# Modulation products moved from TensorE's matrix-vector products to VectorE's running sums

**Trace summary.** One profiled execution on the slowest core, in us unless ns is written; L12 is line 12 of the kernel. 1 busy time (PEld: TensorE's weight loads), 2 busy tenths in 40 slices (PEclk: granted clock), 3 DMA queues, 4 the chain that ended last, 5 costly groups with the idle time before them and its releaser, 6 DMA issues.

```text
span 2638.3 us, 35322 instructions
## 1 busy us (share of the span) xinstructions
PE 2471.1 (94%) x14874; PEld 2015.9 (76%) x14874; DVE 1157.7 (44%) x1937; ACT 977.9 (37%) x1537; POOL 224.6 (9%) x79
## 2 busy tenths in 40 slices
PE   7999999998869999999999999989999977988997
PEld 4777777896647888877777887569987855767997
DVE  3323234234644333334223334845554576642654
ACT  4221223343233322223222223654444544554543
POOL 0000000000020000000000002120003452123000
PEclk8999999999969999999999999989999988999998
DMA  7445442317621223223445332124642201113452
GB/s 270 188 149 221 167 152 96 111 66 287 238 98 64 102 82 126 74 96 113 184 168 201 136 107 86 51 80 153 204 156 86 90 9 46 53 49 112 153 197 83
DMA packets 52495, 336.62 MB, mean 128 GB/s; under 512 B 5616, under 2 KB 7664, under 8 KB 19952
## 3 DMA queue, kind: packets, MB, share of 16 engines
q1 hardware_dynamic: 52336, 334.35, 35.5%
HBM read 333.28 MB, written 1.05 MB: 127 GB/s over the span
## 4 chain that ended last, share of the span: by engine, by line
PE 84%; DVE 8%; ACT 4%; issue 3%; DMA 1%; DVEq 0%; SPq 0%; POOL 0%; ACTq 0%
PE bank L1425 83%; PE bank L1434 2%; DVE temp L1941 1%; DVE column L2214 1%; ACT w_hi L1754 0%; DMA raw<-ada 0%; DMA h<-tokens 0%; DVE temp L2230 0%; DVE l_q L2205 0%; ACT n_hi L1797 0%; DVE w_lo L1953 0%; DVE h L2254 0%; DVE temp L2201 0%; DMA raw<-even_out 0%; DVE e_tile L2115 0%
## 5 line engine op out<-in xcount | busy, mean ns | idle before, releaser
L1425 PE MATMUL bank<-n_hi,w_hi 128*128 128x512 f32 (+1 forms) x2312 | 818.9, 354 | 27.8 <-issue 12.1
L1425 PE MATMUL bank<-n_hi,w_lo 128*128 128x512 f32 (+1 forms) x2312 | 809.6, 350 | 0.0
L1425 PE MATMUL bank<-n_lo,w_hi 128*128 128x512 f32 (+1 forms) x2312 | 809.6, 350 | 0.0
L1953 DVE TENSOR_TENSOR w_lo<-raw,w_hi 128x2048 fp32r<-128x2048 f32 (+2 forms) x204 | 412.4, 2024 | 587.9 <-ACT w_hi L1754 587.9
L1754 ACT ACTIVATE w_hi<-raw 128x2048 fp32r<-128x2048 f32 (+3 forms) x247 | 419.0, 1698 | 504.1 <-DMA raw<-ffn_in 201.9
L1425 PEld LDWEIGHTS bank<-n_hi,w_hi 128*128 128x128 f32 x2312 | 446.0, 193 | 92.9 <-issue 23.5
L1425 PEld LDWEIGHTS bank<-n_hi,w_lo 128*128 128x128 f32 x2312 | 445.2, 193 | 55.8
L1425 PEld LDWEIGHTS bank<-n_lo,w_hi 128*128 128x128 f32 x2312 | 446.2, 193 | 53.0
L2381 POOL TENSOR_TENSOR w_lo<-raw,w_hi 128x2048 fp32r<-128x2048 f32 (+2 forms) x43 | 176.9, 4120 | 2150.3 <-ACT w_hi L1754 2150.3
L1425 PE MATMUL bank<-a_hi,w_hi 128*128 128x512 f32 (+1 forms) x880 | 307.9, 350 | 0.0
L1425 PE MATMUL bank<-a_hi,w_lo 128*128 128x512 f32 (+1 forms) x880 | 305.3, 347 | 0.0
(11 more groups left out here) (313 smaller groups left out, 2458.6 us busy)
## 6 DMA issues: line engine op xcount, KB each, us to landing
raw<-ffn_in SPq DMA_DIRECT2D x88, 1024.0 KB, 5.5
raw<-ada SPq DMA_DIRECT2D x72, 1024.0 KB, 5.0
raw<-ffn_out SPq DMA_DIRECT2D x32, 768.0 KB, 4.2
raw<-mod SPq DMA_DIRECT2D x24, 1024.0 KB, 4.9
raw<-up SPq DMA_DIRECT2D x22, 1024.0 KB, 4.8
raw<-ffn_out SPq DMA_DIRECT2D x32, 640.0 KB, 3.9
raw<-even_in SPq DMA_DIRECT2D x12, 1024.0 KB, 4.8
raw<-mix_out SPq DMA_DIRECT2D x8, 1024.0 KB, 4.7
```

The source lines that it names most:

```text
L1425: return pe.e.matmul(out, lhs, rhs, start=start, stop=stop, skip_group_check=True)
L1953: tt_(out, raw, hi.bitcast(F32), ALU.subtract).then_inc(*up("w_lo", i))
```

**Timings so far.**

| what | value |
|---|---|
| median of 3 runs | 2639.38 us |
| the profiled execution's own time, and its span | 2640.1 us, 2638.3 us |
| busy: TensorE, VectorE, ScalarE, GpSimd | 2471.1, 1157.7, 977.9, 224.6 us |
| chain that ended last: TensorE, VectorE, ScalarE | 84%, 8%, 4% |
| stretch 66 to 132 us (first feed-forward stage, with modulation) | TensorE busy 66.00, VectorE 21.64 us |
| stretch 990 to 1056 us (second stage, without) | TensorE busy 66.00 us in 293 matmuls, VectorE 22.96 us |
| stretch 660 to 726 us (scan, with modulation) | TensorE busy 54.48, VectorE 39.63 us, 239 GB/s |
| modulation weights loaded | 72 + 24 chunks of 1024 KB |

**Reference program.**

```python
def _modulation(s, w, b):                 # s (B, 1024), w (1024, 9 * 1024)
    m = s @ w + b
    return m.reshape(s.shape[0], N_MOD, 1, D_MODEL)

for layer in range(DEPTH):                # DEPTH = 2
    mod = _modulation(silu(c), ada_w[layer], ada_b[layer])
    modc = _modulation(silu(c_ctx), ada_w[layer], ada_b[layer])
    ...                                   # _swiglu, mixer, _swiglu, each with three of the nine sections
# the third block does the same with w_mod (1024, 6 * 1024)
```

**Modification.** All but the first two sections of layer 0 (`rows_now`, which stay as they were) are now computed from chunks of another layout: 512 columns of 4 row tiles. VectorE multiplies each 128x512 row tile by a per-partition scalar and adds it to an accumulator, once for each of the two vectors: 8 operations a chunk (`mod_part`). Once a section of 4 chunks TensorE sums the four accumulators over the partitions by products with ones (`mod_total`), ScalarE copies the row, TensorE turns it (4 transposes) and VectorE adds the bias. The chunk's `raw` buffer is free after the last of its 8 operations. Layer 1's chunks are no longer taken in the scan: four are placed before projections of the mixer, the others in the feed-forward stage after it. In the outward half of a stage a chunk comes with the first of each pair of dense chunks (and with both of the first pair).

```diff
-    def interleave(self, items, every=1, side=0):
+    def interleave(self, items, every=1):
...
-            self.side_step(side)
             active = [x for x in active if next(x, "ended") != "ended"]
...
     def side_step(self, n=1):
         for _ in range(n):
+            self.move_sections()
             if not self.side:
                 return
...
+            name, at, b, half, sec, pair, dest, bias = self.side.pop(0)
+            i, landed, raw, _ = self.next_chunk(name, at, CHUNK, parts=False)
+            before = None if half == 0 else self.opened[b][1]
+            if half == 0:
+                self.opened[b] = ([self.accs.take() for _ in range(2)], i)
+            self.add("mod_part", i=i, before=before, landed=landed, w=raw.rearrange("p (k n) -> p k n", k=4),
+                     c=[[self.mem["silu_c"][:, pair, 4 * half + k, s:s + 1] for s in range(2)] for k in range(4)],
+                     accs=self.opened[b][0])
+            self.done_with(i, ("mod_part", i, 3, 1))
...
+    def move_sections(self, every=False):
+        for x in list(self.sections):
+            x["age"] += 1
+            if x["age"] == 3 or every and x["age"] < 3:
...
+                self.add("mod_total", id=x["id"], bank=bank, freed=freed, accs=x["accs"], row=x["row"], row_freed=row_freed)
...
+            if x["age"] == 4 or every:
...
+                self.add("mod_turn", i=x["id"], row=x["row"], bank=bank, freed=freed, out=x["out"], bias=x["bias"], many=4)
...
                 for i, part in enumerate(parts):
-                    self.side_step()
+                    if i == 0 or q == 0:
+                        self.side_step()
+                    else:
+                        self.move_sections()
...
         for c in range(2):
+            self.side_step()
             self.project("even_in", c, KD, 256, n, src, ready, conv(2 * c, q_t))
...
-        self.interleave([item(d, step) for step in range(TT) for d in range(2)], 2, 2)
+        self.interleave([item(d, step) for step in range(TT) for d in range(2)], 2)
...
+    def mod_total(id, bank, freed, accs, **_):
+        pe.wait_ge(*at("mod_part", id, 3, 1))
+        pe.wait_ge(*at(*freed))
+        for g, (acc, _) in enumerate(accs):
+            m = mm(bank[32 * g:32 * g + 32, :], ones[:, 0:32], acc[:, :], True, True)
+        m.then_inc(*up("mod_total", id))
...
+    def mod_part(i, before, landed, w, c, accs):
+        dve.wait_ge(*at(*landed))
...
+        for k in range(4):
+            for s, (acc, _) in enumerate(accs):
+                if before is None and k == 0:
+                    m = ts_(acc[:, :], w[:, k, :], c[k][s], None, ALU.mult)
+                else:
+                    dve.wait_ge(*(at("mod_part", i, k - 1, s) if k else at("mod_part", before, 3, s)))
+                    m = stt(acc[:, :], w[:, k, :], c[k][s], acc[:, :], ALU.mult, ALU.add)
+                m.then_inc(*up("mod_part", i, k, s))
...
-    base = [16512]
+    base = [1152]
...
+    mem["accs"] = [place(f"acc{i}", [P, TOK]) for i in range(8)]
...
-    nc = bacc.Bacc("TRN2", target_bir_lowering=False, num_devices=1)
+    nc = bacc.Bacc("TRN2", target_bir_lowering=False, num_devices=1, dynamic_dma_scratch_size=1024)
```

More of the change, by code:

```diff
@@ L205, in __init__ @@
         self.a_free, self.a_next = [START] * A_SLOTS, 0
-        self.side, self.side_open = [], None
+        self.accs = Buffers(mem["accs"])
+        self.side, self.sections, self.opened = [], [], {}
         self.squares = []
@@ L317, in modulation @@
     def modulation(self, name, at, pair, dest, bias, sections):
-        self.side += [(name, at, sec, q, pair, dest, bias) for sec in sections for q in range(D // 256)]
+        self.side += [(name, (at + sec) * 4 + 2 * half + b, b, half, sec, pair, dest, bias) for sec in sections
+                      for half in range(2) for b in range(2)]
     def side_step(self, n=1):
         for _ in range(n):
+            self.move_sections()
             if not self.side:
                 return
[L324 to L344, removed]
+            name, at, b, half, sec, pair, dest, bias = self.side.pop(0)
+            i, landed, raw, _ = self.next_chunk(name, at, CHUNK, parts=False)
@@ new lines, in side_step @@
+            before = None if half == 0 else self.opened[b][1]
[5 more added lines that the diff above has]
+            self.done_with(i, ("mod_part", i, 3, 1))
+            if (b, half) == (1, 1):
+                self.sections.append(dict(id=i, age=0,
+                                          accs=self.opened[0][0] + self.opened[1][0], out=dest[:, sec * KD:(sec + 1) * KD, :],
+                                          bias=self.vec(bias[0], bias[1] + sec * KD, KD)))
@@ new lines, in move_sections @@
+    def move_sections(self, every=False):
+        for x in list(self.sections):
+            x["age"] += 1
+            if x["age"] == 3 or every and x["age"] < 3:
+                bank, freed = self.banks.take()
+                x["row"], row_freed = self.temps.take()
+                self.add("mod_total", id=x["id"], bank=bank, freed=freed, accs=x["accs"], row=x["row"], row_freed=row_freed)
+                for acc, _ in x["accs"]:
+                    self.accs.give(acc, ("mod_total", x["id"]))
+                self.banks.give(bank, ("mod_row", x["id"]))
+            if x["age"] == 4 or every:
+                bank, freed = self.banks.take()
+                self.add("mod_turn", i=x["id"], row=x["row"], bank=bank, freed=freed, out=x["out"], bias=x["bias"], many=4)
+                self.temps.give(x["row"], ("mod_turned", x["id"]))
+                self.banks.give(bank, ("mods", x["id"]))
+                self.sections.remove(x)
@@ L348, in finish_side, with rows_now, turn_rows @@
             self.side_step()
-        self.end_side()
+        self.move_sections(True)
+    def rows_now(self, at, dest, sec, q):
+        i, landed, raw, _ = self.next_chunk("ada_first", sec * 4 + q, CHUNK, parts=False)
+        bank, bank_freed = self.banks.take()
+        row, row_freed = self.temps.take()
+        self.add("mod_rows", i=i, landed=landed, w=raw.rearrange("p (k n) -> p k n", k=KD), pair=0, bank=bank,
+                 bank_freed=bank_freed, row=row, row_freed=row_freed)
+        self.done_with(i, ("mod_rows", i))
+        self.banks.give(bank, ("mod_row", i))
+        at = sec * KD + 2 * q
+        return i, row, dest[:, at:at + 2, :], self.vec("ada_b", at, 2)
+    def turn_rows(self, i, row, out, bias):
+        bank, freed = self.banks.take()
+        self.add("mod_turn", i=i, row=row, bank=bank, freed=freed, out=out, bias=bias, many=2)
+        self.temps.give(row, ("mod_turned", i))
+        self.banks.give(bank, ("mod_sum", i))
     def section(self, dest, sec, op, value):
@@ L601, in scale_shift @@
         def scale_shift(q):
-            self.side = [("ada", 0, sec, q, 0, dest, ("ada_b", 0)) for sec in (1, 0)]
-            self.finish_side()
+            rows = [self.rows_now(0, dest, 1, q)]
+            rows.append(self.rows_now(0, dest, 0, q))
+            for x in rows:
+                self.turn_rows(*x)
             self.add("section", view=dest[:, KD + 2 * q:KD + 2 * q + 2, :], op=ALU.add, value=1.0)
@@ L616, in first_ffn @@
         self.drain(norm)
-        self.modulation("ada", 0, 0, dest, ("ada_b", 0), [2, 3, 4, 5, 6, 7, 8])
+        self.modulation("ada", -2, 0, dest, ("ada_b", 0), [2, 3, 4, 5, 6, 7, 8])
         halved = []
@@ L1352, in compose @@
         scales(mods[0], [4, 7], [8])
-        self.modulation("ada", 36, 0, mods[1], ("ada_b", N_MOD * KD), [1, 0, 2, 3, 4, 5, 6, 7, 8])
+        self.modulation("ada", N_MOD - 2, 0, mods[1], ("ada_b", N_MOD * KD), [1, 0, 2, 3, 4, 5, 6, 7, 8])
         self.even_mixer(mods[0])
@@ L1491, in mod_rows, with mod_turn @@
         m.then_inc(*up("mod_rows", i))
-    def mod_turn(i, row, bank, freed, **_):
+    def mod_total(id, bank, freed, accs, **_):
[4 more added lines that the diff above has]
+        m.then_inc(*up("mod_total", id))
+    def mod_turn(i, row, bank, freed, many, **_):
         pe.wait_ge(*at("mod_row", i))
         pe.wait_ge(*at(*freed))
-        for j in range(2):
+        for j in range(many):
             m = turn(bank[:, j * P:(j + 1) * P], row[:, j * P:(j + 1) * P])
@@ L1723, in tensor_program @@
     here = {"begin": begin, "project": project, "project_k": project_k, "project_tokens": project_tokens,
-            "project_values": project_values, "mod_rows": mod_rows, "mod_turn": mod_turn, "sum_square": sum_square,
+            "project_values": project_values, "mod_rows": mod_rows, "mod_total": mod_total, "mod_turn": mod_turn,
+            "sum_square": sum_square,
             "rstd": rstd, "rstd_wide": rstd_wide, "columns_of": columns_of, "decays": decays, "spatial": spatial,
@@ L1759, in mod_rows, with mod_total @@
         run(row[:, 0:256], bank[:, 0:256], ACT.Copy).then_inc(*up("mod_row", i))
+    def mod_total(id, bank, row, row_freed, **_):
+        act.wait_ge(*at("mod_total", id))
```

(33 more changed lines are left out.)

**Predicted.** TensorE was taken to bound the three feed-forward stages, with a VectorE-load loop replacing it: 364 us less some 35, net of the scan's 45 and 10 elsewhere, about +275 us, giving 2915 us, between 2770 and 3030.

**Outcome.** The kernel now needs 16.6% more time.

The changed kernel takes 3078.85 us (median of 4 runs, 3076.53 to 3081.16) against 2639.49 us before: a ratio of 1.1663, 95% interval 1.1649 to 1.1678, which is 439 us more. The profiled execution spans 3078.2 us.

The account below looks back on a forecast made before the run.

Parts of the forecast that it names:

- 364 - 35 - 45 - 10: Sum for the whole kernel: inward chunks' loss, less chunks ready at phase starts, the scan's gain and 10 us elsewhere; about +275 us.
- TensorE bounds the stages before: Three 512-token feed-forward stages: TensorE busy without a gap, about 10.8 us per inward chunk; VectorE busy a third of the time.
- The added work fits by busy time but not by order: Feed-forward stages: 8 added VectorE operations a chunk, about 5.2 us, fit in 10.8 us by busy time, not in VectorE's order.
- The period, about 18 us: Inward chunk's loop: 5.2 + about 6.3 + 1.92 + 2.29 + 2.14 us, against 12.2 with modulation and 10.8 without.
- 6.3 was said: Loop's load part: two issues and a landing of 5.5 us, about 6.3 us together.
- 5.2 was said: Loop's sums: 8 VectorE operations a chunk, each like the 128x512 one of 0.69 us, about 5.2 us.
- The split and the gate: Loop's remaining steps after the dense chunk lands: 1.92 + 2.29 us for the split, 2.14 us for the gate.
- Some 58 inward chunks pay it, 364 us, less some 35 for chunks ready at the start of each phase: Inward halves: 38 chunks lose 5.8 us each and 20 lose 7.2, 364 us, less some 35 for ready chunks.
- The outward halves come out about even: Outward halves of the feed-forward stages: about even, no loss or gain counted.
- The scan gives 45 us: Scan: loses 41.5 us of TensorE's work, credited as 45 us with the turns and waits.
- The other way out, 2565 us, if VectorE never waits for a load: Whole kernel: ring and split hold enough chunks ahead, TensorE's saving stays, about 2565 us; faster by over 0.2%: chance 0.10.
- the saving that the change was to bring: TensorE: 88 chunk products of 1.07 us and most turns removed; some 50 us in the two stages that had modulation.

**Why the prediction was right in the mechanism and wrong in the size.**

The main cause: VectorE's sums stand in a loop with the weight loads. In the fixed order of the queue the next dense chunk is loaded behind the next modulation chunk, whose buffer is free only when VectorE's 8 operations (5.38 us) are done; VectorE's next step is to split that dense chunk, for which it idles 9.5 us; then comes the gate (the activation between a stage's two products), and then the next sums. In the inward half of a feed-forward stage (the products with `ffn_in`) a turn takes 19.14 us where a period took about 12.5 with TensorE's products and 10.8 without; in the outward half (the products with `ffn_out`) the loop is closed as well. With the same four buffers divided, three for the dense chunks and one for the modulation chunks, and the loads of each kind in an order of their own, the kernel took 2570.46 us instead of 3078.85, with all of VectorE's added work still in it. Whether the order of the loads alone would have done it was not tried.

The forecast added up 364 - 35 - 45 - 10, about +275 us. Measured was 325 in the inward halves, 143 in the outward halves, -26 in the mixer and -2 elsewhere: +440 us.

- *TensorE bounds the stages before.* Right: it was busy 421.8 of 428, 368.4 of 372 and 401.7 of 404 us in them, and when the loop was taken away it was without a gap again (130.00 us busy in a stretch of 130).
- *The added work fits by busy time but not by order.* Right. In a stretch of 212 us of the changed kernel's second stage VectorE was busy 100 us and TensorE 155. With a quarter of the added operations VectorE's busy time in the first stage was 170 of 474 us, nearly the share of the kernel before (147 of 428), and that stage was still 45 us longer than before.
- *The period, about 18 us.* Nearly right: 19.14 in the turn that was read, and most others 18.3 to 19.3 by the issues of the modulation loads. The two issues and the landing took 7.5 us (131.07 to 138.60) where 6.3 was said: the 5.5 us for a landing was a median over loads behind a modulation chunk, which took 7.0 in the kernel before too, and loads by themselves, which took 4.9. The sums took 5.38 where 5.2 was said, though 8 times the 0.69 that it was taken from is 5.5. The split and the gate were as said.
- *Some 58 inward chunks pay it, 364 us, less some 35 for chunks ready at the start of each phase.* The size, 329, came out: the six inward halves lost 325 us. That is partly luck. With turns of 18.8 us, against 12.3 before in the two stages that had modulation (38 of the 58) and 10.9 in the one that had none (20), it would be some 405 us, so the chunks that were ready saved nearer 80 than 35 (an estimate), and the two errors cancelled.
- *The outward halves come out about even.* This is the step that failed: a term put at nothing, without a row for it. The six outward halves went from 404.2 to 547.3 us, 143 us of the miss of 165. There a turn took 16.69 us for one dense chunk where two took 17.80 before: the load of `ffn_out` stands behind the modulation chunk just as that of `ffn_in` does. With six of the eight operations left out (4.0 us a chunk) the outward halves got 92 us back, the inward halves 210, and the whole 3.56 us for each of all 88 chunks, so the sums of nearly every chunk lay on the path. The 143 us include 11.3 us at the end of the second stage in which TensorE waited for the last sums.
- *The scan gives 45 us.* Taken out with TensorE's products left as they were, the chunks gave the mixer 44.2 us. But in the changed kernel the mixer gained only 25.6: from its norm to the first scan operation 179.5 us passed instead of 160.3, where four chunks were placed before projections. With a buffer of their own that was 159.6. The loop worked there too, and the prediction had no term for it; this is the other 19 us of the miss.
- *The other way out, 2565 us, if VectorE never waits for a load.* That is what the divided buffers come near to: 2570.46 us, with VectorE's half of the split waiting 197 us for ScalarE's where it waited 877. TensorE's busy time fell from 2471 to 2394 us, so the saving that the change was to bring is real; it needed the loads freed.
- *Not in the prediction: the lower clock.* The mean granted clock fell from 0.962 to 0.905 and was 0.960 with the divided buffers. It was lower in the stretches where TensorE had gaps (0.86 in the stretch of 212 us against 1.00 before). In the turn of 19.14 us, after a gap of 6.06 us, matmuls started 0.43 us apart until 129.03 (the 1.2 GHz level) and 0.23 apart after it (2.4 GHz), and TensorE had still ended them 5.5 us before the next split was done, so the clock cost nothing there. The gaps ended at VectorE's split (260 us in 63 waits), and the clock came back when the loads were freed.

The Trainium skill (Perfetto Trace Analysis, Optimization Strategy) says that the same gap coming again and again on the engine that should be full can mean that there is no room for the next tile, for instance too few buffers. Such a gap did come again and again here (TensorE waited for VectorE's split 63 times, up to 9.4 us), but no buffer was added to close it: four were enough once they were divided by who frees them.

**What to carry to other kernels.**

When work moves to another engine, ask who now frees its input buffer, and what is loaded behind that buffer in the same ring or queue; an engine that both frees a buffer and waits for the load behind it is in a loop, and its period is a sum of latencies, not its busy time. Inputs that different engines free at different paces did better here in rings of their own (2570 against 3079 us). Price such a loop in every phase that has it: a phase that is said to come out even needs a row for it as much as the others. And look whether a median is taken over two kinds of cases: the median load here was neither that of a load by itself nor that of one behind another.

**What the runs showed of the hardware that was not expected.**

The multiply-and-add with a scalar for each partition took 744 ns for 128x512 float32 where the operation with two tensors took 690; eight in a row took 5.38 us, 0.67 each. The multiply alone, with one tensor, took 480 ns. From the changed kernel's list for the accumulators (min, median and max in ns):

```profile
L1992 DVE SCALAR_TENSOR_TENSOR acc<-raw,silu_c,acc x616: 739/744/751, 70.4 to 1965.2; 128x512 f32<-128x512 f32 x154
...
L2015 DVE TENSOR_SCALAR acc<-raw,silu_c x88: 474/480/483, 69.6 to 1921.4; 128x512 f32<-128x512 f32 x88
```

The Trainium skill (VectorE: DVE Perf Modes, The perf-mode tier table) has `tensor_scalar` in float32 from SBUF at twice the rate of `tensor_tensor`. The times here, 480 and 690 ns, are not two to one, but the same operation reading PSUM (`temp<-bank,vectors`, kernel before) took 742 ns for 512 columns and 477 for 256, so 480 for 512 from SBUF is the time of half the columns, which agrees.

Of two loads issued together the second took longer to land. The list of loads of the kernel before for 60 to 160 us, where a load of `ffn_in` is issued 0.37 us behind a modulation chunk, and then the list for 985 to 1060 us, where it is issued by itself (KB each, median us to landing):

```profile
raw<-ffn_in SPq DMA_DIRECT2D x8, 1024.0 KB, 7.0
```

```profile
raw<-ffn_in SPq DMA_DIRECT2D x8, 1024.0 KB, 4.9
```

In the changed kernel's first stage (60 to 210 us) it was 7.0 as well. So the loop did not slow these loads; the median of all 88 rose from 5.5 to 6.9 us because the loads of the second stage now stand behind a modulation chunk too. With layer 1's chunks moved there and still multiplied by TensorE that median was also 6.9, and the kernel took 2639.17 us.
